# Last FFN of a two-layer trunk: gate and value tile as seven products of quarters, and one output projection moved into the FFN before it

## The diff under test

In the last FFN (layer 1, part B) the gate tile and the value tile of one hidden tile are taken as a product of two matrices of 2x2 quarters. The weights are the one factor, gate and value by the two halves of the 1024 inputs. The normalized input is the other, halves of the inputs by halves of the columns (260 each). The product is formed from seven products of sums of quarters in place of eight products of quarters. Each product has 4 input tiles, 260 columns and three matmuls on high and low parts. VectorE forms four sums of weight quarters per tile and the low parts of those sums, and adds the seven products up; GpSimd makes the low parts of the plain quarters and of the down blocks. The input quarters, their sums and their parts are made once. B's output projection and B's norm now stand in groups 9 and 10 of A's FFN, and A's final norm and output inside B's FFN. In all stages GpSimd makes the low part of a weight block in one instruction of 1024 columns in place of two.

```diff
+LAST = 7
 
 IN1 = (12, 13, 14, 15, 20, 21, 22, 23, 0, 1, 2, 3, 4, 5, 6, 7, 8, 9, 10, 11, 16, 17, 18, 19)
 N_IN = {(0, A): 0, (0, B): 1, (1, A): 3, (1, B): 5}
-N_FFN = {(0, A): 2, (0, B): 4, (1, A): 6, (1, B): 8}
+N_FFN = {(0, A): 2, (0, B): 4, (1, A): 6, (1, B): 7}
+
+
+
+PIECE = (0, 1, 3, 4, 5, 6, 7)
+PSTEP = (0, 0, 1, 2, 2, 3, 3)
+PAIRS = ((0, 2), (3, 4), (4, 6), (6, 8))
...
+    def last_ffn(at):
+
+        for f in range(NF):
+            g, kk = f // 2, f % 2
+            for i in range(7):
+                add(("sp", f, i))
+                if i == 1 and f and (kk or f == 2):
+                    add(("hl", 1, B, (f - 1) // 2, (f - 1) % 2))
+                if i == 2 and f + 2 < NF:
+                    add(("wq", f + 2))
+                for s in at.get((f, i), ()):
+                    add(s)
+            add(("hh", 1, B, g, kk))
+            if f + 2 == NF:
+                add(("wd", NG - 1))
+            if kk and g:
+                for m in range(KT):
+                    add(("down", 1, B, g - 1, m))
+                    if m == 1:
+                        add(("hl", 1, B, g, 1))
+                    for s in at.get((f, "down", m), ()):
+                        add(s)
+                if g + 1 < NG:
+                    add(("wd", g))
...
+        for c in range(2):
+            for m in range(KT):
+                add(("dh", c, B, m))
...
-    out(1, B, 8, {2: [("nrm", 7), ("nrv", 7)], 3: [("fin", 0), ("fin", 1)], 4: [("fo", 0), ("fin", 2), ("fin", 3)],
-                  5: [("fo", 2), ("fin", 4), ("fin", 5)], 6: [("fo", 4), ("fin", 6), ("fin", 7)], 7: [("fo", 6)]})
-    ffn(1, B, 9, {}, halves=True)
...
+    outs = []
+    for m in range(KT):
+        outs.append(("out", 1, B, m))
+        if m:
+            outs.append(("xs", LAST, m - 1))
+    outs += [("xs", LAST, KT - 1), ("wq", 0), ("lnw",)]
...
+                          {(8, 2): mix(1, B)[4:6], (8, 4): [("ue", 0), ("dma", "smp1out")], (9, 0): [("ue", 1)] + mix(1, B)[6:8],
+                           (9, 1): mix(1, B)[0:2], (9, 2): mix(1, B)[2:4], (9, "end"): outs,
+                           (9, "down", 2): [("nrm", LAST)], (9, "down", 3): [("nrv", LAST)],
+                           (9, "down", 5): [("wS", 0)], (9, "down", 6): [("xn", 0)], (9, "down", 7): [("xn", 1), ("xn", 2)],
...
+                           (10, 2): [("xn", 7), ("xh", 1), ("xh", 5), ("xt", 0)], (10, 3): [("xt", 1), ("xh", 4), ("xt", 2)],
...
+    for f in range(2, NF):
+
+        if f == 2:
+            places = ((1, 2), (1, 3), (1, 4), (1, 5), (2, 0))
+        elif f == 3:
+            places = ((2, 2), (2, 3), (2, 4), (2, 5), (2, 6))
+        elif f % 2:
+            places = ((f - 2, "down", 6), (f - 1, 0), (f - 1, 1), (f - 1, 2), (f - 1, 4))
+        else:
+            places = ((f - 1, 3), (f - 1, 4), (f - 1, 5), (f - 1, "down", 1), (f - 1, "down", 4))
+        for n, p in enumerate(places):
+            put(p[0], p[1:], ("wH", f, n - 1) if n else ("wS", f))
+
+        put(places[4][0], places[4][1:], ("wL", f, 2))
+        last = (2, 1) if f == 2 else (3, 0) if f == 3 else (f - 1, 5) if f % 2 else (f - 1, "down", 6)
+        put(last[0], last[1:], ("wL", f, 3))
...
+            if k == "sp" and x[2] in (2, 4):
+
+                b = 4 + x[2] // 4
+            else:
+                cur += nb
...
+            def product(u, f, i):
+
+                pe.wait_ge(s_qhi, 4 * f + PSTEP[i] + 1)
+                if PSTEP[i] < 2:
+                    pe.wait_ge(s_qlo, 2 * f + PSTEP[i] + 1)
+                else:
+                    pe.wait_ge(s_qld, 2 * f + PSTEP[i] - 1)
+                if f == 0:
+                    pe.wait_ge(s_xh, KT * 7 + XQ[i] + 1)
+                    pe.wait_ge(s_xl, KT * 7 + i + 1)
+                banks_free(u)
+                b = pl.bank[u]
+                for k in range(KT // 2):
+                    w, e = slice(PIECE[i] * 512 + k * P, PIECE[i] * 512 + (k + 1) * P), slice(k * Q, (k + 1) * Q)
+                    for wt, xt, first, end in ((wqh[f % 2], xqh[i], k == 0, False), (wqh[f % 2], xql[i], False, False),
+                                               (wql[f % 2], xqh[i], False, k == KT // 2 - 1)):
+                        mm = pe.matmul(ps[:, b, 0:Q], wt[:, w], xt[:, e], start=first, stop=end)
+                mm.then_inc(s_unit, 1)
...
+            def set_hi(f, j):
+                if j < 2:
+                    act.wait_ge(s_wq[f % 2], 32 * (f // 2 + 1))
+                else:
+                    act.wait_ge(s_wsum, f + 1)
+                if (f, j) == (0, 0):
+                    act.wait_ge(s_unit, pl.done(("up", 1, A, NG - 1, 3)))
+                e = slice(512 * PAIRS[j][0], 512 * PAIRS[j][1])
+                act.activation(wqh[f % 2][:, e], wqr[f % 2][:, e], ACT.Copy).then_inc(s_qhi, 1)
...
-                    pool.tensor_tensor(lo, raw, hi.bitcast(F32), ALU.subtract).then_inc(s_lo, 1)
-                    return
-                for e in (slice(0, w // 2), slice(w // 2, w)):
-                    last = pool.tensor_tensor(lo[:, e], raw[:, e], hi[:, e].bitcast(F32), ALU.subtract)
-                last.then_inc(s_lo, 1)
+                pool.tensor_tensor(lo, raw, hi.bitcast(F32), ALU.subtract).then_inc(s_lo, 1)
...
+            def set_lo(f, j):
+
+                if j > 1:
+                    return
+                pool.wait_ge(s_qhi, 4 * f + j + 1)
+                pool.wait_ge(s_wsum, f + 1)
+                for n in range(*PAIRS[j]):
+                    e = slice(512 * n, 512 * n + 512)
+                    last = pool.tensor_tensor(wql[f % 2][:, e], wqr[f % 2][:, e], wqh[f % 2][:, e].bitcast(F32), ALU.subtract)
+                last.then_inc(s_qlo, 1)
...
+            def quarter_sum(i):
+
+                v.drain()
+                b11, b12, b21, b22 = xqr[0], xqr[4], xqr[1], xqr[5]
+                if i == 0:
+                    v.tensor_tensor(xqr[6], b22, b12, ALU.subtract)
+                    v.drain()
+                    v.tensor_tensor(b12, b12, b11, ALU.subtract).then_inc(s_xn, 1)
+                elif i == 1:
+                    v.tensor_tensor(xqr[3], b22, xqr[4], ALU.subtract).then_inc(s_xn, 1)
+                else:
+                    v.tensor_tensor(xqr[2], xqr[3], b21, ALU.subtract).then_inc(s_xn, 1)
+
+            def quarter_lo(i):
+                v.drain()
+                v.wait_ge(s_xh, KT * 7 + XQ[i] + 1)
+                v.tensor_tensor(xql[i][:], xqr[i], xqh[i][:].bitcast(F32), ALU.subtract).then_inc(s_xl, 1)
...
+            def set_sums(f):
+
+                a11, a12, a21, a22, s2, s1, s4, s3 = (wqr[f % 2][:, 512 * n:512 * n + 512] for n in range(8))
+                v.drain()
+                v.wait_ge(s_wq[f % 2], 32 * (f // 2 + 1))
+                v.tensor_tensor(s1, a21, a22, ALU.add)
+                v.tensor_tensor(s3, a11, a21, ALU.subtract)
+                v.drain()
+                v.tensor_tensor(s2, s1, a11, ALU.subtract)
+                v.drain()
+                v.tensor_tensor(s4, a12, s2, ALU.subtract).then_inc(s_wsum, 1)
+
+            def sums_lo(f, j):
+                if j < 2:
+                    return
+                v.drain()
+                v.wait_ge(s_qhi, 4 * f + j + 1)
+                e = slice(512 * PAIRS[j][0], 512 * PAIRS[j][1])
+                v.tensor_tensor(wql[f % 2][:, e], wqr[f % 2][:, e], wqh[f % 2][:, e].bitcast(F32), ALU.subtract).then_inc(s_qld, 1)
+
+            def products_sum(it, f, i):
+
+                if i in (0, 2):
+                    return
+                u = pl.u[it]
+                part = lambda n: ps[:, pl.bank[pl.u["sp", f, n]], 0:Q]
+                t = (2 * (f // 2 % 2) + f % 2) * W[B]
+                v.drain()
+                if i == 1:
+                    v.wait_ge(s_eva, pl.evac["sp", f, 0])
+                v.wait_ge(s_unit, u + 1)
+                if i == 1:
+                    v.tensor_tensor(gsum[:, 0:Q], part(1), p1[:], ALU.add).then_inc(s_evd, 1)
+                elif i == 3:
+                    v.tensor_tensor(usum[:], part(3), p1[:], ALU.add).then_inc(s_evd, 1)
+                elif i == 4:
+                    v.tensor_tensor(p1[:], part(4), usum[:], ALU.add)
+                elif i == 5:
+                    v.tensor_tensor(gsum[:, Q:2 * Q], part(5), p1[:], ALU.add).then_inc(s_evd, 1)
+                else:
+                    v.tensor_tensor(usum[:], part(6), usum[:], ALU.add).then_inc(s_evd, 1)
+                    v.drain()
+                    v.tensor_tensor(hf[:, t + Q:t + 2 * Q], part(4), usum[:], ALU.add).then_inc(s_evd, 1)
+                    v.tensor_tensor(hf[:, t:t + Q], usum[:], part(2), ALU.subtract).then_inc(s_evd, 1)
+                    v.drain()
+                    v.wait_ge(s_gsi, f + 1)
+                    v.tensor_tensor(hf[:, t:t + 2 * Q], hf[:, t:t + 2 * Q], gsum[:], ALU.mult).then_inc(s_hm, 1)
```

More of the change, by code:

```diff
@@ L84, in ffn @@
                     add(("nrm", N_FFN[L, X]))
+            for s in at.get((g, "end"), ()):
+                add(s)
             if g:
@@ L87, in ffn @@
```

(148 more changed lines are left out.)

117 lines of the change are left out of this document (89 added, 28 removed), and 4 rows, old and new, of the table outs.

## What the kernel has to compute

```python
def rmsnorm(x, g):
    xf = x.astype(jnp.float32)
    y = xf * lax.rsqrt(jnp.mean(xf * xf, axis=-1, keepdims=True) + EPS)
    return (y * g).astype(x.dtype)
...
def swiglu(h, w_up, w_down):
    g, u = jnp.split(h @ w_up, 2, axis=-1)
    return (jax.nn.silu(g) * u) @ w_down
...
        x = x + mix
        x = x + swiglu(rmsnorm(x, norm_ffn[layer]), ffn_w_up[layer], ffn_w_down[layer])
```

## The kernel as it stood

| | us |
|---|---|
| median of 3 runs | 2465.35 (2464.89 to 2466.52) |
| the profiled execution's own time | 2464.66 |
| its span in the trace | 2462.9 |
| TensorE matmul busy in the span | 2423.2 (98%) |
| TensorE weight load | 2186.7 (89%) |
| VectorE | 967.0 (39%) |
| ScalarE | 868.1 (35%) |
| GpSimd | 1164.1 (47%) |
| chain that ended last: TensorE | 89% |

### Its profile

One profiled execution on the slowest core, in us unless ns is written; L12 is line 12 of the kernel. 1 busy time (PEld: TensorE's weight loads), 2 busy tenths in 40 slices (PEclk: granted clock), 3 DMA queues, 4 the chain that ended last, 5 costly groups with the idle time before them and its releaser, 6 DMA issues.

```text
span 2462.9 us, 37549 instructions
## 1 busy us (share of the span) xinstructions
PE 2423.2 (98%) x15510; PEld 2186.7 (89%) x15510; DVE 967.0 (39%) x1712; ACT 868.1 (35%) x1153; POOL 1164.1 (47%) x933
## 2 busy tenths in 40 slices
PE   8999999999999999999999999999999999999998
PEld 6889997788887978999999989988888889999998
DVE  4513245434444434443333423344434433222224
ACT  5331135343313455443333343244432324222223
POOL 3822137655555344545445550063445645554453
PEclk9999999999999999999999999999999999999999
DMA  8853364322323487422222274422233334222222
GB/s 315 311 197 138 142 227 161 126 77 69 116 83 114 170 276 266 139 72 90 87 77 95 86 268 176 168 88 86 78 108 110 112 137 154 87 95 93 89 86 87
DMA packets 102249, 335.91 MB, mean 136 GB/s; under 512 B 12288, under 2 KB 16192, under 8 KB 102080
## 3 DMA queue, kind: packets, MB, share of 16 engines
q1 hardware_dynamic: 102080, 333.52, 39.7%
HBM read 255.20 MB, written 76.16 MB: 135 GB/s over the span
## 4 chain that ended last, share of the span: by engine, by line
PE 89%; DVE 3%; POOL 2%; issue 2%; POOLq 1%; ACT 1%; DMA 1%; DVEq 1%; SPq 0%; ACTq 0%
PE ps L817 63%; PE ps L872 18%; POOL wl L1441 1%; POOLq L1447 1%; PE ps L912 1%; PE ps L968 1%; PE ps L966 1%; DVE mixl L1825 0%; DMA wr<-in_wblk 0%; PE ps L841 0%; PE ps L1029 0%; PE ps L1026 0%; PE ps L972 0%; PE ps L923 0%; PE ps L940 0%
## 5 line engine op out<-in xcount | busy, mean ns | idle before, releaser
L1441 POOL TENSOR_TENSOR wl<-wr,wh 128x512 fp32r<-128x512 f32 x656 | 863.4, 1345 | 500.3 <-ACT wh L1172 499.8
L817 PE MATMUL ps<-xh,wh 128*128 128x260 f32 (+2 forms) x3296 | 881.7, 322 | 6.1 <-DVE xA L1835 2.2
L817 PE MATMUL ps<-xl,wh 128*128 128x260 f32 (+2 forms) x3296 | 868.1, 318 | 0.0
L817 PE MATMUL ps<-xh,wl 128*128 128x260 f32 (+1 forms) x3280 | 866.5, 319 | 0.0
L817 PEld LDWEIGHTS ps<-xh,wh 128*128 128x128 f32 (+1 forms) x3296 | 543.7, 188 | 60.7 <-issue 16.5
L817 PEld LDWEIGHTS ps<-xl,wh 128*128 128x128 f32 (+1 forms) x3296 | 542.7, 187 | 44.6 <-issue 2.4
L817 PEld LDWEIGHTS ps<-xh,wl 128*128 128x128 f32 x3280 | 541.2, 188 | 44.4
L1172 ACT ACTIVATE wh<-wr 128x1024 fp32r<-128x1024 f32 (+1 forms) x332 | 342.3, 1044 | 268.1 <-DMA wr<-in_wblk 259.8
L872 PE MATMUL ps<-hidh,wh 128*128 128x260 f32 (+1 forms) x1024 | 277.3, 324 | 6.6 <-POOL wl L1441 3.0
L872 PE MATMUL ps<-hidl,wh 128*128 128x260 f32 (+1 forms) x1024 | 274.0, 321 | 0.0
L872 PE MATMUL ps<-hidh,wl 128*128 128x260 f32 (+1 forms) x1024 | 273.5, 320 | 0.0
(11 more groups left out here) (373 smaller groups left out, 2264.9 us busy)
## 6 DMA issues: line engine op xcount, KB each, us to landing
wr<-in_wblk SPq DMA_DIRECT2D x328, 512.0 KB, 3.6
split<-wh SPq DMA_DIRECT2D x64, 512.0 KB, 5.2
split<-wl SPq DMA_DIRECT2D x64, 512.0 KB, 6.3
wh<-split SPq DMA_DIRECT2D x64, 512.0 KB, 3.2
wl<-split SPq DMA_DIRECT2D x64, 512.0 KB, 4.2
xr<-in_xT SPq DMA_DIRECT2D x8, 260.0 KB, 6.5
xB<-in_xT SPq DMA_DIRECT2D x8, 260.0 KB, 6.8
out_yT<-xB SPq DMA_DIRECT2D x8, 260.0 KB, 2.2
```

Source lines behind the costliest of these rows:

```text
L817: mm = pe.matmul(ps[0:cols, b + c, 0:n], wt[:, w], xt[:, e:e + n], start=first, stop=end)
L1441: last = pool.tensor_tensor(lo[:, e], raw[:, e], hi[:, e].bitcast(F32), ALU.subtract)
```

## Forecast, written ahead of the run

TensorE was taken as the bound in the last FFN: 2465 us, less 32 us of removed matmuls, plus 8 us for stalls and a late first product, gave 2441 us, range 2431 to 2459.

## On the chip

Run time stayed within half a per cent, up by 0.43%.

The changed kernel takes 2475.88 us (2473.98 to 2478.52) against 2465.35 us (2464.19 to 2467.26): a ratio of 1.0043, with a 95% interval of 1.0031 to 1.0055. It is slower by about 10 us.

The account below looks back on a forecast made before the run.

Parts of the forecast that it names:

- TensorE is the bound, and 264 x 0.1204 = 31.8 us leave it.: Last FFN: TensorE is busy for all of 331.00 us; 264 fewer matmuls over 22 tiles take 31.8 us off its path.
- Moving the output projection hides almost nothing by itself.: Hand-over of B's output projection to the last FFN: TensorE idles only 0.21 us in 20 us, so moving it hides almost nothing.
- VectorE's work comes to about 31 us per two tiles at most likely, below TensorE's 31.8, so only some stalls follow.: Last FFN: VectorE's 25.4 us per two tiles becomes about 31 if 13.8 us stretch twofold beside GpSimd; TensorE has 31.8.
- Stalls and a late first product, about 8 us together.: Some stalls, and a late first product where A's FFN ends, were expected to add about 8 us together.
- GpSimd's one subtraction per block changes little, since TensorE doesn't wait for it.: Weight blocks: one GpSimd subtraction in place of two changes little, as TensorE doesn't wait for it; no size given.
- The other side as forecast, VectorE paying a doubled price throughout, 2515 us.: Last FFN: VectorE takes 39.2 us per two tiles, 7.4 over TensorE, eleven times: about 2515 us; chance of slower 0.09.

## Looking back

### Why the prediction was wrong

The forecast was 2441 us, faster by 24 us; the kernel takes 2475.9 us, 10 us slower than the 2465.35 us before.

**The main cause.** The seven products take 264 matmuls, 31.8 us, off TensorE, but hand VectorE weight work in its one ordered list. Stretched while GpSimd works, that work stands ahead of the reading of the PSUM banks that the products are written to, so TensorE waits for banks. The last FFN (by VectorE's accumulations, up to the down of its tenth group of two tiles) became only 4.2 us shorter. With VectorE's weight work left out it took 345.3 us in place of 367.1, with GpSimd's low parts left out 342.3 us: either one alone brings back 22 to 25 us, so the loss needs both. Counted from TensorE's first matmul of that FFN it is 346.2 and 348.0 us in place of 372.7, 25 to 27 us back. On top, the stretch in which A's FFN ends and B's begins grew by 13.0 us, and by 2.6 us only with the sums and low parts of the input quarters left out.

Point by point:

- *TensorE is the bound, and 264 x 0.1204 = 31.8 us leave it.* Right: 15246 matmuls in place of 15510, at the old rate where nothing waits. With GpSimd's low parts left out most of it came: a group of two tiles fell from 34.7 to 32.4 us, 2.3 of the 2.9 us that its 24 matmuls are worth.
- *Moving the output projection hides almost nothing by itself.* Right: TensorE idled only 0.3 us there before. With the quarter work left out, the moved projection cost 2.6 us.
- *VectorE's work comes to about 31 us per two tiles at most likely, below TensorE's 31.8, so only some stalls follow.* This step failed, and not in its sum: VectorE was busy 251.4 of 325 us, 77%, or 26.6 us of a usual group of 34.4 us. What was wrong was to compare sums over two tiles. The sum left no overload, but TensorE can run ahead of VectorE only as far as its PSUM banks reach. The four weight sums of a tile stand in one lump, in which VectorE frees no bank. Stretched to 3.9 to 5.0 us it made TensorE wait 0.5 to 2.5 us each time, and the 0.6 to 0.75 us for which VectorE waits at each of several later down tiles can't be moved back. VectorE's share was 75% in the run without GpSimd's low parts, where the same lump took 2.83 to 3.09 us and TensorE waited at most 0.6 us at a time. The sum also put A's final norm at nothing, which the change moves into this FFN: eight instructions of 0.74 to 1.53 us. The two longest waits stand where one of them follows a lump, in groups of 39.2 and 36.8 us in place of 34.4; how much of that the norm makes by itself was not tried apart.
- *Stalls and a late first product, about 8 us together.* Mis-sized: 27.6 us in the last FFN and 13.0 us at the hand-over from A's FFN to it, 40.6 us (from TensorE's first matmul there, 32.3 and 8.2 us). Of the part in the last FFN TensorE's idle time is 20.7 us (325 less 304.3 in most of it). About 5 us are clock: granted 0.93 over 50 us and 0.96 over 40 us, with the two longest waits, which TensorE didn't have before. At the two places read closely, the restart after a wait added about 0.15 us that the trace doesn't show as idle.
- *GpSimd's one subtraction per block changes little, since TensorE doesn't wait for it.* Failed in its reason: TensorE doesn't, but VectorE's instructions beside it take longer. With two instructions per block again, and nothing else changed, the kernel took 2471.0 us, 4.9 us less.
- *The other side as forecast, VectorE paying a doubled price throughout, 2515 us.* It came out slower, but not in that way. The four sums took 3.57 us in place of 2.79 us on average, over a quarter more, and that was enough, in part because of where they stand: with the same work spread over the list the kernel took 2466.1 us, 10 us less, with VectorE just as busy (252.5 us). Of those 10 us, 6.7 came in the two groups with A's final norm behind the lump.

The stretch itself is seen in pairs. The second of the four sums, 512 columns, took 684 ns with GpSimd's low parts left out and 1144 ns on average beside them; one that met a running GpSimd subtraction took 1.77 us and ended 0.55 us behind it. VectorE's accumulation of a down tile, which has one input in PSUM and one in SBUF, stayed at 0.69 to 0.70 us in every kernel. The Trainium skill, "SBUF — State Buffer", section "Who interferes with whom", says that a VectorE instruction with two SBUF inputs contends with a GpSimd instruction that reads SBUF, and its section "SBUF: two separate sides" that whichever starts first gets the shared port pair for the whole instruction while the other fully blocks. The trace agrees: the sum above ended only behind the subtraction, and the low part of an input tile took 1216 ns on average beside GpSimd instructions of 512 columns and 1749 ns beside those of 1024.

What stays open: the last FFN with the sums spread still takes 356.9 us, 17 us more than its matmuls need (371.3 less 31.8 is 339.5), or 22 us counted from TensorE's first matmul there. Its waits are for VectorE's accumulations, most under 0.6 us; whether the stretch or the list's order makes them was not tried apart.

### What to carry to other kernels

When work is moved from the bounding engine to one that serves it, the sum of the server's busy time is not the test: look at the longest run of its list in which it frees nothing, at stretched prices, and hold it against the time that the free buffers cover. Here a run of 2.83 to 3.09 us cost waits of at most 0.6 us, one of 3.9 to 5.0 us waits of up to 2.5. Put added work behind what releases buffers, in pieces smaller than that slack; here that alone gave back 10 us, where leaving the work or the stretch out gave back 25 to 26. Before giving VectorE more instructions with both inputs in SBUF, see what GpSimd runs beside them and how long each of its instructions is.

### What the runs showed of the hardware that was not expected

GpSimd's instruction of 1024 columns takes 2.46 us where two of 512 took 2 x 1.35 us, so it saves GpSimd time, and yet the kernel is 4.9 us slower with it. Shorter instructions on GpSimd helped where VectorE meets one now and then (excess 136 us to 85 us), but not in a dense lump: there, with 256 columns in place of 512, four VectorE sums still took 3.54 us (3.57), since more of them met one: the third and fourth went from 790 and 693 ns to 900 and 880 ns. GpSimd's own time rose there too, from 141.6 to 167.3 of 325 us, so the run doesn't show which of the two kept the lump long.
